# Two layer norms: feature sums moved from VectorE reductions to TensorE products, and a later start for GpSimd's residual passes

## Chip, cores and metric

The kernel runs on all 8 cores of one Trainium2 chip. Every core computes 64 of the 512 tokens. The metric is the device time of the slowest core in microseconds (us).

## What is computed

One block of a diffusion transformer on 512 tokens of width 2048, with 256 context tokens. Differential attention and a gated linear recurrence (eight heads each) are followed by an output projection and a feed-forward part of width 8192. The change lies in the last part:

```
def layer_norm(x, g, b):
    mu = jnp.mean(xf, axis=-1, keepdims=True)
    var = jnp.mean(jnp.square(xf - mu), axis=-1, keepdims=True)
    return (xf - mu) * lax.rsqrt(var + EPS) * g + b

def finish_layer(h, mixed, gt1, sh2, sc2, gt2, w_out, ...):
    y = mixed @ w_out
    h = layer_norm(ALPHA * h + gt1 * y, ln1_g, ln1_b)
    u = modulate(h, sh2, sc2)
    ff = jnp.square(jax.nn.relu(u @ w_ff1)) @ w_ff2
    return layer_norm(ALPHA * h + gt2 * ff, ln2_g, ln2_b)
```

All of it is float32. A weight chunk is split into a high part that TensorE multiplies at its fast rate and a low part that holds the rest.

## The kernel before, in words

**Weight chunks.** All weights of the last part come as chunks of 128 x 1024 floats (512 KB). SyncE issues the load of a chunk (L534) into one of 27 buffers (`rawb`, `raw`). ScalarE writes the high part into a ring of five slots `w` (L1034), VectorE writes the low part (L1339, "the split"), and TensorE multiplies both. The load that reuses a buffer waits for the split of the chunk 27 before it (`lo_ready`), and ScalarE's high part waits for TensorE to be done with the chunk five before it (`chunk_used`). The output projection takes 32 chunks, the feed-forward part 256. The latter has 16 blocks of 512 hidden features with 8 chunks for the first product (L998) and 8 for the second (L949). The first product of block b + 1 goes ahead of the second product of block b.

**The two norms.** Features lie on 128 partitions times 16 tiles, the core's 64 tokens along the free dimension, so `hacc` is 128 x 16 x 64. Norm 0 follows the output projection and norm 1 the feed-forward part. TensorE turns the projected rows in two halves of eight tiles (`turned`, L958, eight products of 64 columns and 16 instructions each). For each half VectorE multiplies by the gate, adds the residual and reduces over its eight tiles (`over_features`, L1800), the first half into `rstd` and the second into `sums`. TensorE adds the partitions up with products of a `ones` matrix (L963, L964). VectorE takes the mean off in one instruction (L1810), ScalarE squares in one (L1293), VectorE multiplies by the factor (L1812) and reduces the squares (L1800), and TensorE sums once more (L966). Then come the root on ScalarE (L1297) and the reciprocal on VectorE (L1818), and the result is finished in halves. In norm 0 two weight chunks are split by VectorE between the halves and one while the root is awaited. No further chunk is split until the norm is over.

**GpSimd's residual passes.** Norm 1 needs ALPHA times the result of norm 0. GpSimd makes it in `hacc` by three passes over 128 x 1024 (L694, L696, L698), which start when norm 0 has delivered `u_ready`, and are read by the first half of norm 1 (`skip_ready`, L1849).

An engine runs its instructions in program order. On TensorE the order at the end is `turned(1, 0)`, three chunks, `turned(1, 1)`, `norm(1)`.

Of the kernel before, what the change touches and what calls it, by code (L numbers as in the profile page):

```python
# [25 lines left out]
P = 128  # L26
# [92 lines left out]
def ada_turns(h, e):  # L119

    return (ADA_FIRST if h == 0 else ADA_LAST if h == HEADS - 1 else ADA_HEAD).count(e)


def ada_own(h, i):

    return int(h > 1 and i in ADA_OWN)


assert sum(ada_turns(h, e) for h in range(HEADS) for e in range(EVENTS)) + sum(ada_own(h, i) for h in range(HEADS) for i in range(OWN_CHUNKS)) + sum(ADA_STEPS.values()) == ADA_TURNS

X_MOD, X_HI, X_LO = 4, (6, 8, 10, 12), (7, 9, 11, 13)

# [39 lines left out]
def build(nc, xc, xt, xown, small, const, masks, wada_early, wada_late, wsmall, wown, wstream, out):  # L172
# [131 lines left out]
    assert cur[0] <= own_end  # L304
    cur[0] = tiny_place
    mean = sb("mean", [P, OWN])
    sums = sb("sums", [P, OWN])
    rstd = sb("rstd", [P, OWN])
    cur[0] = hg_place
    v = sb("v", [P, KT, OWN])  # L310
# [43 lines left out]
    def ps(name, cols):  # L354
# [18 lines left out]
        "y_full", "y_hi", "y_lo", "acc_taken", "o_full", "o_ready", "sq_ready", "ms_full", "root_ready", "scaled",  # L373
        "mix_hi", "mix_ready", "mask_loaded", "gks_zero", "lev_exp", "lev_sum", "lev_ready", "lev_full",
        "lev_taken", "qs_ready", "own_done", "q_turned", "qb_free", "gate_exp", "xo_loaded", "xo_scaled", "y_copied",
        "y_turned", "h_summed", "sq_summed", "ln_mean", "ln_centred", "ln_sq", "ln_var", "ln_std", "rstd_ready",
        "u_full", "u_hi", "u_ready", "skip_ready", "f1_ready", "f_full", "ff_ready", "fhi_ready", "f_ready",
        "out_ready", "out_stored")}
    raw_loaded = [nc.alloc_semaphore(f"raw_loaded{i}") for i in range(RAW_A + IN_PLACE)]
# [140 lines left out]
    with nc.Block() as block:  # L520
# [135 lines left out]
        def _(pool):  # L656
# [33 lines left out]
                    pool.tensor_tensor(qh, qh, total(lfo[d][:, :], l, 1 - q, d).to_broadcast([P, nb, m]), ALU.add).then_inc(S["lev_sum"], 1)  # L690

            pool.wait_ge(S["rstd_ready"], 1)
            pool.wait_ge(S["u_ready"], 2)
            pool.tensor_tensor(hacc[:, :, :], hacc[:, :, :], per_token(rstd[:, :]), ALU.mult)  # L694
            pool.drain()
            pool.tensor_tensor(hacc[:, :, :], hacc[:, :, :], per_feature(lnab[:, 2, :]), ALU.mult)  # L696
# [4 lines left out]
        def _(pe):  # L701
# [257 lines left out]
                ins.then_inc(S["y_turned"], 1)  # L959

            def norm(n):
                pe.wait_ge(S["h_summed"], 2 * n + 2)
                pe.matmul(tb[:, 0:OWN], ones[:, :], rstd[:, :], start=True, stop=False)  # L963
                pe.matmul(tb[:, 0:OWN], ones[:, :], sums[:, :], start=False, stop=True).then_inc(S["ln_mean"], 1)  # L964
                pe.wait_ge(S["sq_summed"], n + 1)
                pe.matmul(tb[:, OWN:2 * OWN], ones[:, :], sums[:, :], start=True, stop=True).then_inc(S["ln_var"], 1)  # L966

            pe.wait_ge(S["mix_ready"], 1)
            pe.wait_ge(S["acc_taken"], 4)
# [54 lines left out]
        def _(act):  # L1024
# [264 lines left out]
                    split_hi(m)  # L1289

            def norm(n):
                act.wait_ge(S["ln_centred"], n + 1)
                act.activation(u[:, :, :], hacc[:, :, :], ACT.Square).then_inc(S["ln_sq"], 1)  # L1293
                if n == 0:
                    split_hi(early[3])
                act.wait_ge(S["ln_var"], n + 1)
                act.activation(rstd[:, :], tb[:, OWN:2 * OWN], ACT.Sqrt, scale=2.0 ** -12 * P / D, bias=sm[:, 8:9]).then_inc(S["ln_std"], 1)  # L1297
# [34 lines left out]
        def _(dve):  # L1332
# [462 lines left out]
                dve.wait_ge(S["chunk_used"], chunks)  # L1795
                dve.tensor_copy(ybuf[:, 1536:2048], acc_all[:, 1536:2048]).then_inc(S["y_copied"], 1)

            def over_features(ap, into):

                return dve.tensor_reduce(into, ap.rearrange("p k n -> p n k"), AX.X, ALU.add)  # L1800

            def half_feature(ap):
                return ap.unsqueeze(2).to_broadcast([P, KT // 2, OWN])

            def norm(n, factor, offset, halves_done):

                dve.wait_ge(S["ln_mean"], n + 1)
                ts(mean[:, :], tb[:, 0:OWN], P / D, None, ALU.mult)
                dve.drain()
                tt(hacc[:, :, :], hacc[:, :, :], per_token(mean[:, :]), ALU.subtract).then_inc(S["ln_centred"], 1)  # L1810
                dve.drain()
                tt(v[:, :, :], hacc[:, :, :], per_feature(factor), ALU.mult)  # L1812
                dve.wait_ge(S["ln_sq"], n + 1)
                over_features(u[:, :, :], sums[:, :]).then_inc(S["sq_summed"], 1)
                if n == 0:
                    split_lo(splits(FF0)[2])
                dve.wait_ge(S["ln_std"], n + 1)
                dve.reciprocal(rstd[:, :], rstd[:, :]).then_inc(S["rstd_ready"], 1)  # L1818
                dve.drain()
                for i, t in enumerate(HALF_TILES):  # L1820
                    tt(v[:, t, :], v[:, t, :], rstd[:, :].unsqueeze(1).to_broadcast([P, KT // 2, OWN]), ALU.mult)
                    if n == 0 and i == 1:
                        hidden_low(0)
                    dve.drain()
                    tt(v[:, t, :], v[:, t, :], half_feature(offset[:, t]), ALU.add).then_inc(halves_done, 1)
# [8 lines left out]
            def projected(i):  # L1834
                t = HALF_TILES[i]
                dve.wait_ge(S["y_turned"], i + 1)
                tt(hacc[:, t, :], turned[:, t, :], half_feature(mod[:, 32 + 8 * i:40 + 8 * i]), ALU.mult)
                dve.drain()
                dve.wait_ge(S["xo_scaled"], 1)
                tt(hacc[:, t, :], hacc[:, t, :], xo[:, t, :], ALU.add)  # L1840
                dve.drain()
                over_features(hacc[:, t, :], sums[:, :] if i else rstd[:, :]).then_inc(S["h_summed"], 1)

            def expanded(i):
                t = HALF_TILES[i]
# [1 line left out]
                tt(u[:, t, :], turned[:, t, :], half_feature(mod[:, 80 + 8 * i:88 + 8 * i]), ALU.mult)  # L1847
                dve.drain()
                dve.wait_ge(S["skip_ready"], 1)  # L1849
                tt(hacc[:, t, :], hacc[:, t, :], u[:, t, :], ALU.add)  # L1850
                dve.drain()
                over_features(hacc[:, t, :], sums[:, :] if i else rstd[:, :]).then_inc(S["h_summed"], 1)

            projected(0)
            rows_copy(FF0)
# [134 lines left out]
```

## Time and profile before

| | |
|---|---|
| time of the runs, median (lowest to highest) | 1292.7 us (1292.12 to 1302.01) |
| the profiled execution | 1302.6 us |
| its span, slowest core (core 3) | 1300.9 us |
| spans of the cores | 1279.3 to 1300.9 us |
| busy: TensorE, VectorE, ScalarE, GpSimd | 85%, 79%, 52%, 5% |
| bytes moved over the span | 260 GB/s mean |

The profile is that of one execution on its slowest core. Its times begin at the core's first instruction, and the time of the execution is 1.7 us longer than the span. Norm 0 lies near 890 to 908 us, the feed-forward part from 905 to 1282 us, and norm 1 after it.

### The profile page before, as it was taken

The page shows a single profiled execution, that of the slowest core. Times are in us where ns is not written, and L with a number is a line of the kernel's source. Part 1 is how long each engine was busy: PE and PEld are TensorE (multiplying, and loading weights), DVE is VectorE, ACT ScalarE, POOL GpSimd, SP SyncE. Part 2 cuts the span into 40 slices and gives each one's busy share as a digit, 9 for nine tenths or more (in the row PEclk, how much of TensorE's full clock was granted, in tenths as well). Part 3 has the DMA queues.
Part 4 walks back from the last instruction along what each step waited for, and adds up shares of the span by engine and source line. Part 5 has one row for each costly group of instructions (what it writes and reads, how often), then busy time and mean ns, then how long its engine had stood idle before and what let it go on. Part 6 is the DMA issues. An engine that isn't in the chain of part 4 may idle for free.

```text
span 1300.9 us, 15002 instructions; the slowest of 8 cores (1279.3 to 1300.9 us)
## 1 busy us (share of the span) xinstructions
PE 1105.5 (85%) x5266; PEld 842.1 (65%) x5266; DVE 1027.0 (79%) x1398; ACT 672.6 (52%) x843; POOL 71.5 (5%) x66
## 2 busy tenths in 40 slices
PE   4777898999999999999789988785788988787775
PEld 1222587888888888887677876654556665554464
DVE  4787648787887888785898775698899998777877
ACT  3776534444353434423454432374587877666663
POOL 0322400000000000000050000000100000000000
PEclk8888999999999999999899999787899899889977
DMA  9999655877788787855555689987899999999992
GB/s 274 319 330 333 223 174 173 264 229 254 244 245 253 231 277 228 253 196 148 147 163 142 206 282 312 312 283 256 268 331 325 334 332 326 328 332 331 327 347 84
DMA packets 91929, 338.82 MB, mean 260 GB/s; under 512 B 10512, under 2 KB 11216, under 8 KB 87760
## 3 DMA queue, kind: packets, MB, share of 16 engines
q1 hardware_dynamic: 89136, 331.01, 79.5%
q10 hardware_dynamic: 2720, 6.85, 1.6%
q8 instruction: 43, 0.70, 0.2%
q14 instruction: 30, 0.25, 0.1%
HBM read 337.27 MB, written 0.56 MB: 260 GB/s over the span
## 4 chain that ended last, share of the span: by engine, by line
DVE 35%; DMA 31%; PE 14%; issue 9%; ACT 5%; DVEq 5%; SPq 0%; ACTq 0%; POOL 0%; POOLq 0%
DVE w L1339 17%; DMA rawb<-wstream 12%; DMA adab<-wada_late 11%; DVE adab L1663 5%; PE acc L750 4%; DMA raw<-wown 4%; ACT w L1034 3%; PE acc L949 3%; PE sc L889 2%; DMA xst<-xc 2%; DMA raw<-wstream 2%; DVE g L1523 1%; DVEq L1594 1%; PE sc L838 1%; PE tb L917 1%
## 5 line engine op out<-in xcount | busy, mean ns | idle before, releaser
L750 PE MATMUL acc<-x,w 128*128 128x512 f32 (+1 forms) x1920 | 368.7, 350 | 4.0 <-DVE w L1339 4.0
L1339 DVE TENSOR_TENSOR w<-rawb,w 128x1024 fp32r<-128x1024 f32 x268 | 320.7, 1241 | 51.6 <-ACT w L1034 49.9
L750 PEld LDWEIGHTS acc<-x,w 128*128 128x128 f32 x1920 | 307.7, 189 | 51.3 <-issue 4.3
L1034 ACT ACTIVATE w<-rawb 128x1024 fp32r<-128x1024 f32 x268 | 271.5, 1051 | 58.6 <-DMA rawb<-wstream 38.9
L1034 ACT ACTIVATE w<-raw 128x1024 fp32r<-128x1024 f32 (+1 forms) x144 | 150.3, 1049 | 203.3 <-DMA raw<-wstream 119.9
L1339 DVE TENSOR_TENSOR w<-raw,w 128x1024 fp32r<-128x1024 f32 (+1 forms) x144 | 173.6, 1216 | 61.4 <-ACT w L1034 60.9
L1663 DVE CUSTOM_DVE_ANT_0 adab<-adab,silrow 128x1024 f32<-128x1024 f32 x128 | 156.0, 1219 | 45.2 <-DMA adab<-wada_late 45.0
L998 PE MATMUL sc<-w,uhl 128*128 128x512 f32 x512 | 149.9, 436 | 22.4 <-DVE w L1339 9.5
L949 PE MATMUL acc<-w,fhl 128*128 128x512 f32 x512 | 145.0, 430 | 26.9 <-DVE w L1339 24.0
L998 PEld LDWEIGHTS sc<-w,uhl 128*128 128x128 f32 x512 | 99.5, 208 | 71.9 <-issue 32.8
L949 PEld LDWEIGHTS acc<-w,fhl 128*128 128x128 f32 x512 | 99.3, 205 | 65.6 <-ACT w L1034 28.0
L838 PE MATMUL sc<-w,silc 128*4 128x512 f32 x256 | 83.3, 467 | 45.3 <-DVE w L1421 44.2
L1421 DVE TENSOR_TENSOR w<-adar,w 128x1024 fp32r<-128x1024 f32 x64 | 77.1, 1233 | 31.8 <-ACT w L1063 31.8
L838 PEld LDWEIGHTS sc<-w,silc 128*4 128x4 f32 x256 | 21.1, 93 | 102.9 <-issue 62.1
L1063 ACT ACTIVATE w<-adar 128x1024 fp32r<-128x1024 f32 x64 | 64.7, 1049 | 38.4 <-DMA adar<-wada_early 29.4
L768 PE MATMUL qb<-w,x 128*128 128x384 f32 (+1 forms) x312 | 54.5, 317 | 6.1 <-ACT qc L1124 6.1
L768 PEld LDWEIGHTS qb<-w,x 128*128 128x128 f32 x312 | 49.1, 188 | 10.2 <-issue 8.5
L889 PE MATMUL sc<-dah,xk 128*128 128x512 f32 x168 | 45.1, 419 | 10.1 <-ACT xk L1160 7.5
L904 PE MATMUL acc<-w,w 128*128 128x256 f32 x256 | 40.0, 302 | 13.2 <-DVE w L1606 13.2
L949 PE MATMUL acc<-w,mix 128*128 128x512 f32 x128 | 38.5, 448 | 12.1 <-DVE w L1339 11.9
L904 PEld LDWEIGHTS acc<-w,w 128*128 128x128 f32 x256 | 35.6, 201 | 18.4 <-issue 15.1
L889 PEld LDWEIGHTS sc<-dah,xk 128*128 128x128 f32 x168 | 32.8, 203 | 18.4 <-issue 10.5
(237 smaller groups left out, 1060.3 us busy)
## 6 DMA issues: line engine op xcount, KB each, us to landing
rawb<-wstream SPq DMA_DIRECT2D x268, 512.0 KB, 18.4
adab<-wada_late SPq DMA_DIRECT2D x128, 512.0 KB, 5.1
raw<-wstream SPq DMA_DIRECT2D x99, 512.0 KB, 5.7
adar<-wada_early SPq DMA_DIRECT2D x32, 1024.0 KB, 9.7
raw<-wown SPq DMA_DIRECT2D x41, 512.0 KB, 5.5
xst<-xc ACTq DMA_DIRECT2D x16, 384.0 KB, 9.5
xkf<-xt SPq DMA_DIRECT2D x14, 384.0 KB, 4.9
mrow<-rows SPq DMA_DIRECT2D x16, 256.0 KB, 4.3
```

The costliest lines, as they stand in the source:

```text
L750: ins = pe.matmul(bank[:, lo:hi], w2[slot_of(n)][:, w, kk * P:(kk + 1) * P], x2[:, CK * j + kk, lo // OWN:hi // OWN, x, :], start=j == 0 a ...
L768: ins = pe.matmul(qb[:, P * (b0 - 3 * t):P * (b1 - 3 * t)], x2[:, t, A0 // OWN, :, :], w2[slot_of(n)][:, w, P * (b0 - first):P * (b1 - fir ...
L838: ins = pe.matmul(sc[0:4, g % 2 * 512:(g % 2 + 1) * 512], silc4[:, 2 * j + kk, :], w2[ada_ring_at(n) % RING_A][:, w, kk * 512:(kk + 1) * 512],
L889: ins = pe.matmul(bank, slab(i)[:, x, t * P:(t + 1) * P], maps[a][:, t, :], start=p == 0 and t == 0, stop=p == 2 and t == NT_TILES - 1)
L904: ins = pe.matmul(acc_all[:, 2 * HV * h:2 * HV * (h + 1)], y2[m % 2][:, h, :, :], w2[slot_of(n)][:, :, HV * h:HV * (h + 1)], start=i == 0 ...
L949: ins = pe.matmul(acc_all[:, col:col + 512], act, w2[slot_of(n)][:, w, b * 512:(b + 1) * 512], start=first and w == 0, stop=last and w == ...
L998: ins = pe.matmul(sc[:, 0:512], uhl[:, 2 * i + kk, :, :], w2[slot_of(n)][:, w, kk * 512:(kk + 1) * 512], start=i == 0 and kk == 0 and w == ...
L1034: act.activation(whi(slot)[:, 0:width(n)], buf[:, 0:width(n)], ACT.Copy).then_inc(S["hi_ready"], 1)
L1063: act.activation(whi(ada_ring_at(n) % RING_A), adar[t % 4][:, 2 * half:2 * half + 2, :].rearrange("p k n -> p (k n)"), ACT.Copy).then_inc( ...
L1339: tt(wlo(slot)[:, 0:w], raw_of(n)[0][:, 0:w], w2[slot].bitcast(f32)[:, 0, 0:w], ALU.subtract).then_inc(S["lo_ready"], 1)
L1421: tt(wlo(ada_ring_at(n) % RING_A), adar[t % 4][:, 2 * half:2 * half + 2, :].rearrange("p k n -> p (k n)"), w2[ada_ring_at(n) % RING_A].bit ...
L1663: dve.tensor_tensor_reduce(adab[b][:, :], adab[b][:, :], silrow[:, b * 1024:(b + 1) * 1024], 1.0, 0.0, ALU.mult, ALU.add, madd[:, t:t + 1] ...
```

## The change

The reductions on VectorE go. TensorE sums with `ones` products over all sixteen tiles of `hacc` and of the squares in `u`, 64 columns each, accumulated in `tb`. The products of each half wait for that half only. The mean is taken off in two halves, and ScalarE squares in two halves. GpSimd's three passes wait until TensorE has used all chunks ahead of the tenth block's first product (`ff1_chunk(9, 0)` is the 136th chunk of the feed-forward part).

```
+RESIDUAL_BLOCK = 9
...
             pool.wait_ge(S["rstd_ready"], 1)
-            pool.wait_ge(S["u_ready"], 2)
+            pool.wait_ge(S["chunk_used"], ff1_chunk(RESIDUAL_BLOCK, 0))
...
             def norm(n):
-                pe.wait_ge(S["h_summed"], 2 * n + 2)
-                pe.matmul(tb[:, 0:OWN], ones[:, :], rstd[:, :], start=True, stop=False)
-                pe.matmul(tb[:, 0:OWN], ones[:, :], sums[:, :], start=False, stop=True).then_inc(S["ln_mean"], 1)
-                pe.wait_ge(S["sq_summed"], n + 1)
-                pe.matmul(tb[:, OWN:2 * OWN], ones[:, :], sums[:, :], start=True, stop=True).then_inc(S["ln_var"], 1)
+                for i, tiles in enumerate(HALF_TILES):
+                    pe.wait_ge(S["h_added"], 2 * n + i + 1)
+                    for t in range(tiles.start, tiles.stop):
+                        ins = pe.matmul(tb[:, 0:OWN], ones[:, :], hacc[:, t, :], start=t == 0, stop=t == KT - 1)
+                ins.then_inc(S["ln_mean"], 1)
+                for i, tiles in enumerate(HALF_TILES):
+                    pe.wait_ge(S["ln_sq"], 2 * n + i + 1)
+                    for t in range(tiles.start, tiles.stop):
+                        ins = pe.matmul(tb[:, OWN:2 * OWN], ones[:, :], u[:, t, :], start=t == 0, stop=t == KT - 1)
+                ins.then_inc(S["ln_var"], 1)
...
             def norm(n):
-                act.wait_ge(S["ln_centred"], n + 1)
-                act.activation(u[:, :, :], hacc[:, :, :], ACT.Square).then_inc(S["ln_sq"], 1)
+                for i, t in enumerate(HALF_TILES):
+                    act.wait_ge(S["ln_centred"], 2 * n + i + 1)
+                    act.activation(u[:, t, :], hacc[:, t, :], ACT.Square).then_inc(S["ln_sq"], 1)
...
-                tt(hacc[:, :, :], hacc[:, :, :], per_token(mean[:, :]), ALU.subtract).then_inc(S["ln_centred"], 1)
+                for t in HALF_TILES:
+                    tt(hacc[:, t, :], hacc[:, t, :], mean[:, :].unsqueeze(1).to_broadcast([P, KT // 2, OWN]), ALU.subtract).then_inc(S["ln_centred"], 1)
                 dve.drain()
                 tt(v[:, :, :], hacc[:, :, :], per_feature(factor), ALU.mult)
-                dve.wait_ge(S["ln_sq"], n + 1)
-                over_features(u[:, :, :], sums[:, :]).then_inc(S["sq_summed"], 1)
...
-                tt(hacc[:, t, :], hacc[:, t, :], xo[:, t, :], ALU.add)
-                dve.drain()
-                over_features(hacc[:, t, :], sums[:, :] if i else rstd[:, :]).then_inc(S["h_summed"], 1)
+                tt(hacc[:, t, :], hacc[:, t, :], xo[:, t, :], ALU.add).then_inc(S["h_added"], 1)
...
-                tt(hacc[:, t, :], hacc[:, t, :], u[:, t, :], ALU.add)
-                dve.drain()
-                over_features(hacc[:, t, :], sums[:, :] if i else rstd[:, :]).then_inc(S["h_summed"], 1)
+                tt(hacc[:, t, :], hacc[:, t, :], u[:, t, :], ALU.add).then_inc(S["h_added"], 1)
```

## Rows read from the trace of the kernel before

**Rows 1.** The page's DMA line: busy tenths of the DMA engines in 40 slices.

```profile
DMA  9999655877788787855555689987899999999992
```

**Rows 2.** Chain of waits of core 3: start us, us, what.

```profile
1049.54 14.76 DVE w L1339 x13
...
1064.96 20.45 DMA rawb<-wstream
```

**Rows 3.** Busy time by stretch: stretch, us, engines, granted clock, DMA share, GB/s.

```profile
905.00:909.00 4.00, 3.48 (x8) 2.80 (x9) 3.21 (x5) 2.52 (x3) 1.21 (x1) 0.50 0.00 1
909.00:919.00 10.00, 5.98 (x20) 3.93 (x20) 10.00 (x5) 5.18 (x5) 7.45 (x3) 0.84 0.62 159
921.00:928.00 7.00, 5.22 (x19) 3.76 (x17) 4.85 (x5) 3.42 (x5) 0.00 (x0) 0.56 1.01 369
935.00:945.00 10.00, 7.83 (x36) 5.66 (x35) 8.50 (x10) 6.70 (x9) 0.00 (x0) 1.00 0.91 301
1064.00:1250.00 186.00, 148.46 (x537) 101.95 (x536) 151.62 (x145) 128.58 (x134) 0.00 (x0) 0.91 1.00 330
```

**Rows 4.** Timeline after norm 0, and L1339's durations within 908.9 to 917.7.

```profile
907.79 3.26 POOL L694 TENSOR_TENSOR hacc<-hacc,rstd 128x1024 f32<-128x1024 f32 x1 [222.27 <-DVE uhl L1830]
...
914.03 2.70 POOL L698 TENSOR_TENSOR hacc<-hacc,lnab 128x1024 f32<-128x1024 f32 x1
...
L1339 DVE TENSOR_TENSOR w<-rawb,w x3: 2919/2921/3430, 908.7 to 914.9; 128x1024 fp32r<-128x1024 f32 x3
...
917.74 6.89 DVE L1339 TENSOR_TENSOR w<-rawb,w 128x1024 fp32r<-128x1024 f32 x6
```

**Rows 5.** DMA issues and L1339's instructions from 1250 us to the end.

```profile
rawb<-wstream SPq DMA_DIRECT2D x7, 512.0 KB, 17.7
...
L1339 DVE TENSOR_TENSOR w<-rawb,w x20: 1214/1224/1227, 1249.6 to 1278.3; 128x1024 fp32r<-128x1024 f32 x20
```

**Rows 6.** Timeline of norm 0: second half turned, added, mean.

```profile
889.50 2.00 PE L958 MATMUL sc<-stack,ybuf 128*128 128x64 f32 x16 [0.92 <-DVE ybuf L1796]
...
893.23 0.69 DVE L1840 TENSOR_TENSOR hacc<-hacc,xo 128x512 f32<-128x512 f32 x1
...
896.22 0.23 DVE L1808 TENSOR_SCALAR mean<-tb 128x64 f32<-128x64 f32 x1 [1.21 <-PE tb L964]
```

**Rows 7.** Timeline of norm 1.

```profile
1283.33 2.00 PE L958 MATMUL sc<-stack,ybuf 128*128 128x64 f32 x16 [1.18 <-ACT ybuf L1273]
...
1286.13 0.69 DVE L1850 TENSOR_TENSOR hacc<-hacc,u 128x512 f32<-128x512 f32 x1
...
1289.12 0.23 DVE L1808 TENSOR_SCALAR mean<-tb 128x64 f32<-128x64 f32 x1 [1.21 <-PE tb L964]
1289.42 1.23 DVE L1810 TENSOR_TENSOR hacc<-hacc,mean 128x1024 f32<-128x1024 f32 x1
1290.68 1.06 ACT L1293 ACTIVATE u<-hacc 128x1024 f32<-128x1024 f32 x1 [7.40 <-DVE hacc L1810]
...
1291.88 1.86 DVE L1800 TENSOR_REDUCE sums<-u 128x64 f32<-128x1024 f32 x1
...
1293.79 0.69 PE L966 MATMUL tb<-sums,ones 128*128 128x64 f32 x2 [4.71 <-DVE sums L1800]
```

**Rows 8.** L1306, a ScalarE copy of half the size.

```profile
L1306 ACT ACTIVATE uhl<-v x2: 629/630/630, 904.1 to 906.3; 128x512 fp32r<-128x512 f32 x2
```

**Rows 9.** Timeline: two runs of 64-column products on TensorE.

```profile
739.84 3.68 PE L917 MATMUL tb<-stack,ybuf 128*128 128x64 f32 x32
...
836.90 6.92 PE L917 MATMUL tb<-stack,ybuf 128*128 128x64 f32 x32
```

**Rows 10.** Busy time and granted clock (third from the right) in three stretches.

```profile
837.00:843.80 6.80, 6.80 (x34) 6.80 (x33) 2.45 (x3) 0.00 (x0) 0.00 (x0) 0.50 0.99 337
1283.30:1285.40 2.10, 2.00 (x16) 1.86 (x16) 0.04 (x1) 0.00 (x0) 0.00 (x0) 1.00 0.00 0
1285.40:1289.20 3.80, 1.12 (x4) 0.93 (x4) 2.44 (x4) 0.00 (x0) 0.00 (x0) 0.53 0.00 0
```

More of the change, by code:

```diff
@@ L306, in build @@
     mean = sb("mean", [P, OWN])
-    sums = sb("sums", [P, OWN])
     rstd = sb("rstd", [P, OWN])
@@ L375, in build @@
         "lev_taken", "qs_ready", "own_done", "q_turned", "qb_free", "gate_exp", "xo_loaded", "xo_scaled", "y_copied",
-        "y_turned", "h_summed", "sq_summed", "ln_mean", "ln_centred", "ln_sq", "ln_var", "ln_std", "rstd_ready",
+        "y_turned", "h_added", "ln_mean", "ln_centred", "ln_sq", "ln_var", "ln_std", "rstd_ready",
         "u_full", "u_hi", "u_ready", "skip_ready", "f1_ready", "f_full", "ff_ready", "fhi_ready", "f_ready",
@@ L1796, in rows_copy @@
                 dve.tensor_copy(ybuf[:, 1536:2048], acc_all[:, 1536:2048]).then_inc(S["y_copied"], 1)
-            def over_features(ap, into):
-                return dve.tensor_reduce(into, ap.rearrange("p k n -> p n k"), AX.X, ALU.add)
             def half_feature(ap):
```

## Prediction

> **What bounds the kernel now.** I began with the page's slices, to see what is full while the changed code runs. The DMA engines are at nine tenths or more from slice 30 almost to the end [rows 1]. The chain of waits then says since when the loads set the end: until 1064 us it runs through VectorE's splits, and from 1064.96 us it goes from one load of weights to the next [rows 2]. In the stretch from there to 1250 us the DMA share is 1.00 at 330 GB/s, while VectorE is busy for 151.62 of 186 us [rows 3]. A chunk of 512 KB (524 kB) takes 524 / 330 = 1.59 us at that rate, and a split takes 1.22 us. So the feed-forward part ends when the stream of loads ends, and what happens at its start counts only as far as it leaves the stream idle. The reader should then look at the stretches at the start. From 905 to 909 us the share is 0.00, from 909 to 919 us 0.62 at 159 GB/s, then 1.01 [rows 3]. All 27 buffers are full there, and a load starts only when a split frees a buffer. An idle microsecond of the stream here is one at the end, because the bytes left are the same. So two stretches matter: norm 0 with the splits behind it, which delays the stream, and norm 1, which is the end of the kernel itself with nothing beside it.
>
> **GpSimd's passes leave the start.** The three passes lie between 907.79 and 914.03 + 2.70 = 916.73 us. The three splits that run beside them take 3.43, 2.92 and 2.92 us. Before and after them a split takes 1.22 us, and six in a row 6.89 us [rows 4]. The loss of VectorE is 3.43 + 2.92 + 2.92 - 3 x 1.22 = 5.6 us. What does the stream lose? With no passes the first split ends at 908.8 as now, and the splits then come faster than one in 1.59 us, so the fourth chunk could start 3 x 1.59 us later, at 913.5. Today the fourth split ends at 914.9 + 2.92 = 917.8 us. That gives 4.3 us, the lower bound. The upper bound comes from the bytes: (330 - 159) x 10 us and (330 - 301) x 10 us are missing in two stretches [rows 3], together 2.0 MB or 6.1 us at 330 GB/s. It is high, as the stream made up a part at 369 GB/s in 921 to 928. I take 5.6 us, the price on VectorE, which lies between the two: -5.6 us.
>
> **GpSimd's passes arrive in the tenth block.** Their price on VectorE is the same 5.6 us, if they hold up splits as they do now. The 136 chunks ahead of them are used near 1095 us (the stream left the backlog at 1064, and the blocks last 16 x 1.59 = 25 us each). There VectorE has 186 - 151.62 = 34.4 us idle in 186 us [rows 3] to take it up. The cover of the stream is larger: from 1250 us on VectorE has 20 splits to make and SyncE 7 loads to issue, so 13 chunks are issued and not yet split [rows 5], of 27 possible. VectorE would have to fall back by another 14 chunks, 22 us of stream, before a load waits. Without that cover it would cost the 5.6 us. I take 0. Only GpSimd waits at the new place, nothing is queued behind the passes, and their reader, norm 1, comes over 150 us later. No DMA is queued on that engine.
>
> **Price of a `ones` product.** Each one is two instructions with 64 columns and a float32 weight load, the shape of L917 and L958. Two runs of 32 such instructions took 3.68 and 6.92 us [rows 9], the second one at a granted clock of 0.50, 1.2 GHz [rows 10]; so 0.115 us an instruction at full and 0.216 us at half clock. A sum over 16 tiles is 32 instructions, 3.7 or 6.9 us, eight tiles 1.85 or 3.45 us, and some 0.2 us pass until the last result is out.
>
> **Mean of norm 0.** The second turning ends at 889.50 + 2.00 = 891.5, and the first eight products follow, beside VectorE's work on the second half. That is added at 893.23 + 0.69 = 893.9. The mean starts now at 896.22 [rows 6]. At full clock the second eight run from 893.95 to 895.8, and the mean starts at 896.0: -0.2 us. At half clock all 32 take from 891.5 to 898.4 and the mean starts near 898.7: +2.4 us. I take -0.2, since before 891.5 the products stand close together.
>
> **Mean of norm 1.** The turning ends at 1285.33, the second half is added at 1286.82, and the mean starts now at 1289.12 [rows 7]. At full clock the first eight last until 1287.2, the second until 1289.0, the mean starts at 1289.2: +0.1 us. At half clock they end at 1292.2, so +3.3 us. The clock is 1.00 in 1283.3 to 1285.4 and 0.53 in the next 3.8 us, where TensorE was busy for only 1.12 us [rows 10]; with the products behind the turning it is busier, and I take the middle, +1.7 us.
>
> **Variance, in both norms.** Now 5.36 us pass from the start of the mean (1289.12) to the end of the last product (1293.79 + 0.69) [rows 7]; norm 0 repeats it. After the change: 0.30 us to the start of the subtraction, 0.69 us for its first half (a half-size instruction such as the 0.69 us add in rows 7), 0.63 us for the first half's square [rows 8], 0.1 us between them, then the 32 instructions and 0.2 us. The second subtraction and square lie beside the first eight products, and the multiplication by the factor lies beside all of them. At full clock this is 5.6 us, +0.2; at half clock 8.8 us, +3.5. So what ends last is no longer the reduction (1.86 us) but TensorE. Before this sum TensorE is idle for some 1.7 us while it waits for mean, subtraction and square, and in the stretch 1285.40 to 1289.20 an idle time of that kind went with the fall to 0.53 [rows 10]. Nothing shown says whether the clock has fallen before the sum or falls within it; I take the middle, +1.8 us in each norm.
>
> **A rule weighed.** The products have 64 columns and back-to-back weight loads, and 6.8 us of them without a gap stayed at 0.50 [rows 10]. "TensorE: Matmul & The Clock Gate" of the Trainium skill (Part 1) says that the throttled state is the default and that activity releases it. By that rule alone the denser sums would run at full clock and the two norms would cost together +0.3 us; by the row they don't win the clock back once it has fallen.
>
> **Sum.** On the profiled execution of 1302.6 us: -5.6 (passes leave) + 0 (passes arrive) - 0.2 + 1.7 (means) + 1.8 + 1.8 (variances) = -0.5 us, 1302.1 us. The bounds are -6.1 + 0.3 = -5.8 us and -4.3 + (2.4 + 3.3 + 3.5 + 3.5) = +8.4 us. The profiled execution lies 10 us above the median of the runs, so the difference is carried over: 1292.7 - 0.5 = 1292.2 us. The reductions that leave VectorE (1.86 us here) give back nothing beyond this: in norm 0 it waits for the root afterwards, and splits that it could make sooner are not in its order.
>
> **Rivals.**
> - **The sums run at full clock.** Then the norms cost +0.3 us and the total is -5.3 us, 1287.4 us. For it: the clock is 1.00 in the turning just ahead [rows 10]. Against it: the idle time between mean and variance. This is also where the rule named above leads. Chance 0.22.
> - **The sums run at half clock, slower than before.** TensorE's 64-column products take 6.9 us a sum. The cost is 12.7 us against 5.6 us of gain, +7.1 us, 1299.8 us. It decides from the point at which more than about 45% of the extra time for half clock is paid (5.6 of 12.7). For it: the clock had fallen by 1285.4, before any sum [rows 10], and did not rise over 6.8 us of such products. Chance 0.15.
> - **The move of the passes brings nothing.** If the stream were held up in the tenth block as at the start, the 5.6 us are paid there and +5.1 us remain: 1297.8 us. For it: the two engines would hold each other up there as now. Against it: 13 of 27 buffers in hand [rows 5]. Chance 0.10. "SBUF — State Buffer" of the Trainium skill (SBUF: two separate sides) has VectorE and GpSimd share one port pair, which an instruction holds until it ends. The three splits beside three passes agree with that (2.92 us each, a pass of 2.70 us), and by it the splits of the tenth block are held up too.
>
> **How the numbers follow.** The forecast, half of the extra time paid, has 0.48; 0.05 is left for what I don't see. All cases lie within 13 us of 1292.7, the 1% which a measurement of this kernel can tell from no change. The range reaches from the first rival, 1287.4 less 0.9 us for the scatter of the runs, to the second, 1299.8: 1286.5 to 1300. Within 1%: 0.92. Faster by over 1% would need more than twice the largest gain: 0.03. Slower by over 1% needs the second rival and a run in the upper part of the scatter shown: 0.05.
>
> **What would show it.** Right: the splits after norm 0 take 1.22 us each while GpSimd is idle; the share of the DMA engines is above 0.9 from about 911 us on; GpSimd's passes lie near 1090 us with three splits of about 2.9 us beside them and no drop of the DMA share there; VectorE ends the first run of splits some 5 us sooner after norm 0. In the norms the 32 instructions of a variance take between 3.7 and 6.9 us with a granted clock between 0.5 and 1. Wrong: a DMA share below 1 near the passes, a sum at 3.7 us in both norms (then the time is near 1287), or both sums at 6.9 us (then near 1300). The prediction would also be wrong if the stream ran slower once it starts earlier, since its rate may depend on the other cores: it was 369 GB/s after the gap and 330 in the long stretch [rows 3].

## The result and the profile after

The changed kernel takes 1299.03 us (median of 20 runs, 1293.77 to 1310.76), the kernel before beside it 1296.24 us (20 runs, 1291.57 to 1355.52). The ratio is 1.0038, 95% interval 1.002 to 1.0056: 4.9 us slower, with an interval of 2.6 to 7.3 us. Forecast were 0.5 us less, so the direction was wrong. In some executions of every kernel the cores of one die run at a lower granted clock and end last; the ratio leaves such executions out, and on the other chips of the experiments most executions were of that kind, so there medians of one group are compared, and for the second group also cores 0 to 3 alone.

The profiled execution took 1304.0 us with a span of 1301.9 us on core 2. Its stretches (stretch, us, TensorE, its weight loads, VectorE, ScalarE, GpSimd, granted clock, DMA share, GB/s) answer to [rows 3] and [rows 10]:

```profile
895.70:902.70 7.00, 7.00 (x32) 6.87 (x32) 2.31 (x2) 1.46 (x2) 0.00 (x0) 0.50 0.68 260
905.00:909.00 4.00, 1.96 (x5) 1.58 (x6) 3.12 (x5) 1.83 (x3) 0.00 (x0) 0.50 0.00 2
...
911.00:919.00 8.00, 6.02 (x26) 4.69 (x25) 8.00 (x8) 7.26 (x8) 0.00 (x0) 0.99 0.86 261
919.00:935.00 16.00, 14.77 (x70) 11.30 (x70) 14.15 (x16) 10.49 (x12) 0.00 (x0) 1.00 0.99 325
...
1088.00:1098.00 10.00, 5.11 (x19) 3.10 (x17) 10.00 (x5) 5.89 (x6) 7.90 (x3) 0.88 1.02 326
...
1279.80:1286.60 6.80, 6.80 (x33) 6.68 (x32) 1.38 (x2) 0.00 (x0) 0.00 (x0) 0.50 0.00 0
1288.50:1295.40 6.90, 6.90 (x32) 6.82 (x32) 1.11 (x1) 0.46 (x1) 0.00 (x0) 0.50 0.00 0
```

Two things are to be seen. Behind norm 0 the stream of loads is at 0.86 and then 0.99, where it had been at 0.62 (the prediction's sign was above 0.9 from the start); beside the passes in the tenth block (1088 to 1098 us) it stays at 1.02. And in three of the four sums of this core, TensorE is busy all the time at half clock.

The splits (here L1346) show the same. This is their line from 908 to 921 us, the first part of it to be compared with [rows 4]:

```profile
L1346 DVE TENSOR_TENSOR w<-rawb,w x11: 1214/1217/1225, 909.1 to 920.9; 128x1024 fp32r<-128x1024 f32 x11
```

Not one of eleven is held up. The first ten splits in a row end 5.6 us sooner after their start than in the kernel before, whose line (core 3) stands first here:

```profile
907.56 17.06 DVE L1339 TENSOR_TENSOR w<-rawb,w 128x1024 fp32r<-128x1024 f32 x10
...
909.08 11.44 DVE L1346 TENSOR_TENSOR w<-rawb,w 128x1024 fp32r<-128x1024 f32 x10
```

In the tenth block the slowest takes 3.41 us:

```profile
L1346 DVE TENSOR_TENSOR w<-rawb,w x6: 1212/2069/3407, 1086.4 to 1097.7; 128x1024 fp32r<-128x1024 f32 x6
```

The timeline of norm 1 answers to [rows 7]:

```profile
1277.90 2.00 PE L959 MATMUL sc<-stack,ybuf 128*128 128x64 f32 x16 [1.18 <-ACT ybuf L1279]
...
1279.73 6.93 PE L966 MATMUL tb<-hacc,ones 128*128 128x64 f32 x32
...
1286.70 0.23 DVE L1811 TENSOR_SCALAR mean<-tb 128x64 f32<-128x64 f32 x1 [5.31 <-PE tb L966]
1287.00 1.29 DVE L1814 TENSOR_TENSOR hacc<-hacc,mean 128x512 f32<-128x512 f32 x2
...
1288.41 7.09 PE L971 MATMUL tb<-u,ones 128*128 128x64 f32 x32 [1.75 <-ACT u L1300]
1295.54 0.31 ACT L1304 ACTIVATE rstd<-tb,sm 128x64 f32<-128x64 f32 x1 [6.58 <-PE tb L971]
```

From the last turning's start to the root it takes 17.6 us; in the kernel before it took 11.2. On most other cores the sum of the mean was not slow. On core 1 of the same execution the same products run at full clock, and only the squares' sum at half:

```profile
1268.43 2.00 PE L959 MATMUL sc<-stack,ybuf 128*128 128x64 f32 x16 [1.18 <-ACT ybuf L1279]
1270.27 3.74 PE L966 MATMUL tb<-hacc,ones 128*128 128x64 f32 x32
1275.75 7.09 PE L971 MATMUL tb<-u,ones 128*128 128x64 f32 x32 [1.75 <-ACT u L1300]
```

So I read the same stretches on all eight cores of every profile. Each is the difference of two start times in the timeline: A, norm 0, second turning to mean; B, norm 0, mean to root; C, root of norm 0 to the first split behind the norm; D, that split to the third turning (the stream); E, norm 1, last turning to mean; F, norm 1, mean to root (the start of each). The last column, T, goes from the start of A to the last instruction. Medians of the eight cores in us, lowest and highest in brackets where they differ by more than 1 us:

| kernel | A | B | C | D | E | F | T |
|---|---|---|---|---|---|---|---|
| before | 6.7 | 5.41 | 5.93 | 369.0 (367.0 to 370.0) | 5.79 | 5.40 | 411.1 (410.1 to 414.0) |
| changed | 6.8 (6.6 to 8.3) | 8.83 | 6.28 | 361.3 (359.6 to 362.8) | 5.61 (two at 8.8, 9.3) | 8.78 | 411.0 (409.0 to 414.6) |
| e1, passes only | 6.7 | 5.41 | 5.93 | 364.6 (363.0 to 365.6) | 5.79 | 5.40 | 406.4 (405.9 to 407.9) |
| e2, sums only | 6.7 (6.7 to 8.7) | 8.83 | 6.28 | 370.2 (369.0 to 371.6) | 6.95 (four at 8.3 to 9.0) | 8.83 | 421.8 (419.0 to 425.4) |
| e3, filled | 7.1 (6.7 to 8.2) | 6.23 (5.5 to 9.4) | 6.28 | 364.1 (362.8 to 365.4) | 5.61 | 5.53 | 408.0 (405.7 to 410.4) |
| e4, halves reduced | 6.7 | 4.45 | 7.51 | 363.9 (362.5 to 365.7) | 5.79 | 4.42 | 406.2 (404.2 to 407.4) |
| e5, mean by products | 7.3 (6.6 to 8.5) | 5.41 | 6.28 | 364.2 (363.3 to 364.8) | 5.61 (two at 9.2) | 5.40 | 408.0 (405.7 to 410.4) |
| e6, changed again | 8.3 (6.7 to 9.3) | 8.83 | 6.28 | 364.7 (363.0 to 365.3) | 5.61 (one at 8.5) | 8.82 | 414.6 (412.9 to 416.5) |
| e7, split later | 6.7 | 4.45 | 6.38 | 365.2 (364.8 to 367.1) | 5.79 | 4.42 | 405.6 (404.9 to 407.4) |
| e8, nine passes | 6.8 | 5.41 | 5.93 | 364.5 (362.4 to 366.4) | 5.79 | 5.40 | 406.1 (404.1 to 407.9) |
| e9, wide products | 6.7 | 6.25 | 6.59 | 364.2 (362.6 to 365.2) | 5.79 | 6.25 | 408.7 (406.5 to 411.6) |

The repeats e10, e11 and e12 have T at 405.6, 407.0 and 408.0 us. What lies ahead of A is code that the change leaves alone, and it scatters: in the profile of the changed kernel it takes 868.3 to 887.3 us, in that of the kernel before 869.1 to 889.5, and both times the core that ended last had the longest. So a time, which is that of one core, can lie some us beside what the stretches say.

### The profile page after: what moved, and what is told of

It is laid out like the page before. It is cut to its first block, busy times and chain, and to the rows that moved or that the text cites. A ratio compares the mean times of both kernels' runs of the same rounds, so it can differ in the third digit from the quotient of the medians.

```text
span 1301.9 us, 15228 instructions; the slowest of 8 cores (1280.1 to 1301.9 us)
## 1 busy us (share of the span) xinstructions
PE 1125.1 (86%) x5382; PEld 868.6 (67%) x5382; DVE 1018.9 (78%) x1394; ACT 672.2 (52%) x845; POOL 69.0 (5%) x66
## 4 chain that ended last, share of the span: by engine, by line
DVE 32%; DMA 29%; PE 21%; issue 8%; ACT 5%; DVEq 4%; POOL 1%; SPq 0%; ACTq 0%; POOLq 0%
DVE w L1346 17%; DMA rawb<-wstream 12%; PE acc L751 9%; DMA adab<-wada_late 8%; DVE adab L1670 4%; ACT w L1040 4%; PE sc L890 3%; DMA raw<-wstream 3%; DMA xst<-xc 3%; DMA raw<-wown 2%; PE acc L950 2%; DVE g L1530 1%; PE tb L971 1%; DVEq L1601 1%; PE tb L918 1%
## 5 line engine op out<-in xcount | busy, mean ns | idle before, releaser
L1346 DVE TENSOR_TENSOR w<-rawb,w 128x1024 fp32r<-128x1024 f32 x268 | 319.7, 1240 | 45.0 <-ACT w L1040 43.4
L1346 DVE TENSOR_TENSOR w<-raw,w 128x1024 fp32r<-128x1024 f32 (+1 forms) x144 | 173.6, 1215 | 58.2 <-ACT w L1040 57.8
L1004 PE MATMUL sc<-w,uhl 128*128 128x512 f32 x512 | 146.4, 428 | 22.4 <-DVE w L1346 9.7
```

What stands on the lines that cost most here:

```text
L1004: ins = pe.matmul(sc[:, 0:512], uhl[:, 2 * i + kk, :, :], w2[slot_of(n)][:, w, kk * 512:(kk + 1) * 512], start=i == 0 and kk == 0 and w == ...
L1346: tt(wlo(slot)[:, 0:w], raw_of(n)[0][:, 0:w], w2[slot].bitcast(f32)[:, 0, 0:w], ALU.subtract).then_inc(S["lo_ready"], 1)
```

## The experiments

They ran in three groups on other chips, slower than the first, with the kernel before at a median of 1334.33 us (e1 to e4), 1343.20 us (e5 to e8) and 1338.56 us (e9 to e12). Only e1 has an interval, so a difference of one or two us between two kernels is not shown. For cores 0 to 3 of the second group I took the median span of the four in each execution, and the median of that over the executions: 1291.9 us before, 1289.9 in e5, 1295.7 in e6, 1286.2 in e7 and 1286.7 in e8.

**e1, the passes alone.**

```
 kernel before:
-            pool.wait_ge(S["u_ready"], 2)
+            pool.wait_ge(S["chunk_used"], ff1_chunk(9, 0))
```

> The kernel before with one edit: GpSimd's three passes wait for the tenth block, the norms keep VectorE's reductions. Theory A (the passes' start next to norm 0 was worth 5.6 us or more of the stream of loads, and the sums of products give it all back): the stretch from the first split behind norm 0 to the third turning shrinks from 369 us to about 361 us on all cores, as it did in the changed kernel, and the time is 5.6 to 7.7 us below before, a ratio of 0.994 to 0.996. Rival B (the move of the passes brings little, the loss of the changed kernel is small and lies in the norms): ratio 0.999 to 1.001, the stretch above 367 us.

Measured: 1330.46 us against 1334.33, ratio 0.9948 (0.9904 to 0.9993). D is 364.6 us, 4.4 us below the profile of before and 5.6 us below e2 of the same chip. The splits behind norm 0 (core 6) are not held up:

```profile
934.16 11.55 DVE L1339 TENSOR_TENSOR w<-rawb,w 128x1024 fp32r<-128x1024 f32 x10
```

Theory A holds for the passes: rival B wanted D above 367 us. D did not reach the 361 us that I had expected from the changed kernel's profile, and by the medians the gain is 3.9 us, less than the 5.6 to 7.7 expected.

**e2, the sums alone.**

```
 changed kernel:
-            pool.wait_ge(S["chunk_used"], ff1_chunk(RESIDUAL_BLOCK, 0))
+            pool.wait_ge(S["u_ready"], 2)
```

> The changed kernel with one edit undone: GpSimd's passes start when norm 0 is over, as before. Theory A: the stretch is back at 369 us, each variance takes 8.8 us from the start of the mean to the root instead of 5.4 us, and the time is 7 to 11 us above before, a ratio of 1.0055 to 1.0085. Rival B: ratio 1.003 to 1.005, the same as the changed kernel, since the passes make no difference.

Measured: 1346.98 us, 12.6 us above before (ratio of the medians 1.0095), above the expected 7 to 11. D is back at 370.2 us with held-up splits and a starved stream (core 7, the line of the splits from 940 to 955 us, and the stretches from 941):

```profile
L1346 DVE TENSOR_TENSOR w<-rawb,w x4: 1218/2920/3447, 944.9 to 952.3; 128x1024 fp32r<-128x1024 f32 x4
```

```profile
941.00:945.00 4.00, 2.13 (x5) 1.75 (x6) 3.12 (x6) 2.00 (x3) 0.00 (x0) 0.50 0.00 2
945.00:955.00 10.00, 6.12 (x20) 4.01 (x19) 10.00 (x4) 6.34 (x7) 8.68 (x3) 0.84 0.47 139
```

The first ten splits take 17.08 us there, against 11.55 in e1 on the same chip:

```profile
944.91 17.08 DVE L1346 TENSOR_TENSOR w<-rawb,w 128x1024 fp32r<-128x1024 f32 x10
```

Core 7 was the slowest core of that execution (1345.2 us). Against the kernel before its norms cost -0.1 (A) + 3.4 (B) + 0.35 (C) + 3.2 (E) + 3.4 (F) = 10.3 us. Rival B has fallen.

**e3 and e12, TensorE kept busy.** Products that nobody reads go into a free bank ahead of the last turning of each norm and between its two sums.

```
 changed kernel:
+            def fill(count):
+                for i in range(count):
+                    pe.matmul(qb[:, :], mix[:, 0, :, :], mix[:, 0:4, :, :], start=True, stop=True)
...
                 ins.then_inc(S["ln_mean"], 1)
+                fill(6)
...
+            fill(4)
             turned(0, 1)
...
+            fill(4)
             turned(1, 1)
```

> The changed kernel with products of 512 columns added on TensorE that nobody reads, into a free bank: four ahead of the last turning of each norm, where TensorE waits for the copied rows, and six between the sum of the mean and the sum of the squares, where it waits for ScalarE. Theory A (the sums are slow only because TensorE's clock is at 1.2 GHz when they run): the granted clock stays at 1.00 through both sums, a sum of 32 instructions takes 3.7 us instead of 6.9, the variance 5.6 to 6.0 us instead of 8.8, the mean of norm 1 is about 5.6 us on all cores, and the time is 5 to 7.5 us below before, ratio 0.994 to 0.996. Rival C (the sums are slow because of their weight loads, whatever the clock): the variance stays at 8.8 us or longer, as the added products come on top, ratio 1.004 or above.

> The kernel of e3 once more. Theory A, by the terms that e3's trace showed (stream -5.6, variance of norm 0 +0.8 with up to +4 on single cores, behind its root +0.35, variance of norm 1 +0.1, mean of norm 0 +0.4 to +1.4, mean of norm 1 -0.2 us): -4 us where the counted core has the usual terms, and -1 us where it has the longest ones, ratio 0.997 to 0.999, behind e1. If the clock explained less than that: the ratio of the changed kernel, 1.003 to 1.005.

Measured: e3 1332.91 us, 1.4 us below before; e12 1337.94, 0.6 us below before. In norm 1 all 16 cores of the two profiles have E at 5.61 and F at 5.53 or 5.54 us. TensorE's timeline of norm 1 on core 1 of e3, and its granted clock in the second sum:

```profile
1294.38 1.07 PE L965 MATMUL qb<-mix 128*128 128x512 f32 x4
1295.71 2.00 PE L959 MATMUL sc<-stack,ybuf 128*128 128x64 f32 x16 [0.27 <-ACT ybuf L1287]
1297.55 3.74 PE L971 MATMUL tb<-hacc,ones 128*128 128x64 f32 x32
1301.09 1.63 PE L965 MATMUL qb<-mix 128*128 128x512 f32 x6
1303.03 3.79 PE L977 MATMUL tb<-u,ones 128*128 128x64 f32 x32 [0.31 <-ACT u L1308]
```

```profile
1303.10:1306.70 3.60, 3.60 (x32) 3.58 (x32) 1.13 (x1) 0.48 (x1) 0.00 (x0) 1.00 0.00 0
```

The same 32 instructions take 3.79 us instead of 7.09, with more work around them, so rival C has fallen: the clock makes the difference. In norm 0 filling helped less (B at 6.23 us, where 5.6 to 6.0 were expected). There TensorE waits for the second half's addition too, and on 12 of the 16 cores the clock fell during the mean's sum. On nine of these it was back at 1.00 before the squares' sum or in its first 1.1 us, behind the six wide products; core 3 of e3 is one of them, with the stretches before and after the rise:

```profile
899.63 3.50 PE L971 MATMUL tb<-hacc,ones 128*128 128x64 f32 x16 [0.82 <-DVE hacc L1850]
902.89 2.91 PE L965 MATMUL qb<-mix 128*128 128x512 f32 x6
905.60 4.20 PE L977 MATMUL tb<-u,ones 128*128 128x64 f32 x32
```

```profile
905.70:906.60 0.90, 0.90 (x7) 0.90 (x5) 0.90 (x2) 0.68 (x1) 0.00 (x0) 0.50 0.07 27
906.80:909.70 2.90, 2.90 (x27) 2.86 (x26) 0.42 (x1) 0.00 (x0) 0.00 (x0) 1.00 0.42 83
```

On three it stayed down through the whole squares' sum (B at 9.39 us), as on core 1 of e3:

```profile
905.69 1.95 PE L971 MATMUL tb<-hacc,ones 128*128 128x64 f32 x16
908.47 2.81 PE L971 MATMUL tb<-hacc,ones 128*128 128x64 f32 x16 [0.83 <-DVE hacc L1850]
911.04 2.91 PE L965 MATMUL qb<-mix 128*128 128x512 f32 x6
913.74 6.92 PE L977 MATMUL tb<-u,ones 128*128 128x64 f32 x32
```

Both gains fell short of what was expected (5 to 7.5 us in e3, 1 to 4 in e12) and of the some 4 us that the median terms give. A single core with B at 9.39 us pays 4 us, and the slowest core counts: in the profile of e12 it was such a core, in that of e3 it was not. T is 1.6 us above e1's in e3 and 2.4 above e10's in e12.

**e4 and e11, halves without products.** Late passes, subtraction and squares in halves, VectorE reduces each half.

```
 e1:
...
-                tt(hacc[:, :, :], hacc[:, :, :], per_token(mean[:, :]), ALU.subtract).then_inc(S["ln_centred"], 1)
+                for t in HALF_TILES:
+                    tt(hacc[:, t, :], hacc[:, t, :], mean[:, :].unsqueeze(1).to_broadcast([P, KT // 2, OWN]), ALU.subtract).then_inc(S["ln_centred"], 1)
+                for i, t in enumerate(HALF_TILES):
+                    dve.wait_ge(S["ln_sq"], 2 * n + i + 1)
+                    over_features(u[:, t, :], sums[:, :] if i else sums2[:, :]).then_inc(S["sq_summed"], 1)
                 dve.drain()
                 tt(v[:, :, :], hacc[:, :, :], per_feature(factor), ALU.mult)
-                dve.wait_ge(S["ln_sq"], n + 1)
-                over_features(u[:, :, :], sums[:, :]).then_inc(S["sq_summed"], 1)
...
```

> The late passes with the subtraction and the squares in halves, but VectorE reduces the squares of each half (two reductions of 128x512 as they come, the multiplication by the factor behind them) and TensorE adds two products; the mean is as before. Theory A: from the mean to the root 4.4 us instead of 5.4 us; in norm 0 VectorE's one split then lies ahead of the reciprocal and takes most of it back, in norm 1 about 0.7 us remain. With the late passes 6 to 8.5 us below before, ratio 0.9935 to 0.9955, at or below the kernel that only moves the passes. Rival B: ratio 0.999 to 1.000.

> The kernel of e4 once more beside e1: variance 4.4 us in both norms, in norm 0 the reciprocal waits for VectorE's split; 0.7 to 1 us below e1, so 5 to 8 us below before, ratio 0.994 to 0.9965. If the halves bring nothing: the ratio of e1.

Measured: e4 1328.70 us, 5.6 us below before and 1.8 below e1; e11 1332.38, 6.2 us below before and 0.2 below e10. e4 stayed just short of the 6 us expected, and e11 short of the 0.7 us below e10. B and F are 4.4 us as expected. But in norm 0 C is 7.51 us, where e1 has 5.93, so B and C together are 0.6 us longer than in e1. There the reciprocal waits for the split; this is core 1 of e4:

```profile
904.52 1.23 DVE L1820 TENSOR_TENSOR v<-hacc,lnab 128x1024 f32<-128x1024 f32 x1 [0.45 <-issue]
905.66 1.22 DVE L1343 TENSOR_TENSOR w<-rawb,w 128x1024 fp32r<-128x1024 f32 x1
906.80 0.54 DVE L1824 RECIPROCAL rstd<-rstd 128x64 f32<-128x64 f32 x1
```

The 1 us of norm 1 cannot be told from the scatter of the medians.

**e5, only the mean by products.** In the changed kernel the variance is back to one subtraction, one square, VectorE's reduction and one product.

```
 changed kernel, TensorE's part of the variance:
-                for i, tiles in enumerate(HALF_TILES):
-                    pe.wait_ge(S["ln_sq"], 2 * n + i + 1)
-                    for t in range(tiles.start, tiles.stop):
-                        ins = pe.matmul(tb[:, OWN:2 * OWN], ones[:, :], u[:, t, :], start=t == 0, stop=t == KT - 1)
-                ins.then_inc(S["ln_var"], 1)
+                pe.wait_ge(S["sq_summed"], n + 1)
+                pe.matmul(tb[:, OWN:2 * OWN], ones[:, :], sums[:, :], start=True, stop=True).then_inc(S["ln_var"], 1)
...
```

> The changed kernel with only the mean summed by 32 products; the variance is back to one subtraction, one square, VectorE's reduction and one product. The late passes stay. Theory A (the losses are two variances of 3.4 us each, and means that run at half clock on some cores): from mean to root 5.4 us, the mean of norm 1 at 5.6 us on most cores and near 9 us on some, the time 3 to 6 us below before, ratio 0.9955 to 0.998. Rival D (the means cost as much as the variances): ratio 1.000 or above.

Measured: 1341.30 us, 1.9 us below before, just short of the range's end. It is 7.7 us below e6, the changed kernel on the same chip (5.8 on cores 0 to 3, and 6.6 by T), which fits two variances of 3.4 us each. Rival D has fallen. The remaining distance to e8, 3.8 us (3.2 on cores 0 to 3, 1.9 by T), goes with the means and C, in which the two kernels differ.

**e6, the changed kernel again.**

> The changed kernel itself, on the chip of the other experiments of this call. Theory A by its terms: -5.6 to -7.7 us for the stream, +6.8 us for the two variances, +0.4 us behind the root of norm 0, and up to +3.4 and +1.7 us where the clock falls before a mean; as the slowest core is counted, most of these last: +2 to +6 us, ratio 1.001 to 1.005.

Measured: 1349.02 us, 5.8 us above before, ratio of the medians 1.0043, as expected. On cores 0 to 3 it is 3.8 us above before.

**e7, the split moved out of the norm.**

```
 e4:
-                if n == 0:
-                    split_lo(splits(FF0)[2])
...
-            for m in splits(FF0)[3:]:
+            for m in splits(FF0)[2:]:
                 split_lo(m)
```

> The late passes and VectorE's reductions of the squares in halves, as in e4, with the one split that VectorE makes in norm 0 moved behind the norm, where it no longer holds up the reciprocal. Theory A: variance 4.4 us in both norms, in norm 0 the reciprocal 0.35 us behind the start of the root, the first weight product of the feed-forward part 1.5 to 2 us earlier than in e1; the time 6.5 to 9 us below before and 1 to 2 us below e1, ratio 0.993 to 0.995. Rival: the split that comes later starves TensorE and frees its buffer later, and the 1 us is lost again, the same ratio as e1.

Measured: 1339.75 us, 3.5 us below before (runs from 1334.55 to 1345.38), not the 6.5 to 9 us expected. B + C + D is 376.0 us, against 375.8 in e8. So what B gained in norm 0 is not there at the third turning, as the rival said. Its time lies 2.3 us above e8's, but T lies 0.5 us below, and so do cores 0 to 3 (1286.2 against 1286.7): the 2.3 us are not in what the edit touches.

**e8, nine passes instead of three.**

```
 e1:
+            for i in range(6):
+                pool.tensor_tensor(v[:, :, :], hacc[:, :, :], per_feature(lnab[:, 2, :]), ALU.mult)
+                pool.drain()
```

> The kernel that only moves the passes (e1), with six more passes over 128x1024 ahead of the three in the tenth block, whose result nobody reads; nine passes instead of three, so VectorE should lose near 17 us there. Theory A (the cover is 14 chunks, 22 us of stream): the DMA share stays at 1.00 beside them and the time is that of e1, within 1 us, ratio 0.994 to 0.996. Rival E (what VectorE loses there is lost at the end): 11 us above e1, ratio 1.002 to 1.004.

Measured: 1337.47 us, 5.7 us below before (5.2 on cores 0 to 3), and D is 364.5 us, as in e1. GpSimd's timeline and the stretches beside it, on core 6:

```profile
1127.81 16.13 POOL L695 TENSOR_TENSOR v<-hacc,lnab 128x1024 f32<-128x1024 f32 x6 [409.51 <-PE acc L952]
1144.08 3.19 POOL L697 TENSOR_TENSOR hacc<-hacc,rstd 128x1024 f32<-128x1024 f32 x1
```

```profile
1120.00:1140.00 20.00, 15.06 (x48) 10.71 (x48) 18.50 (x13) 12.24 (x13) 11.62 (x5) 0.76 1.01 338
1144.00:1169.00 25.00, 20.66 (x64) 14.37 (x64) 23.49 (x18) 14.17 (x16) 8.59 (x3) 0.70 1.00 330
1169.00:1200.00 31.00, 28.66 (x116) 20.40 (x115) 29.50 (x29) 23.76 (x26) 0.00 (x0) 0.92 1.01 325
```

VectorE is behind and catches up until 1200 us, and the stream stays at 1.00. Rival E has fallen, and with it the third rival of the prediction.

**e9, wide products.** The squares' sum in one product of 512 columns for each half and a reduction by VectorE out of the bank, with late passes.

```
 e1, TensorE's part:
+                for i, t in enumerate(HALF_TILES):
+                    pe.wait_ge(S["ln_sq"], 2 * n + i + 1)
+                    ins = pe.matmul(qb[:, :], ones[:, :], u[:, t, :], start=i == 0, stop=i == 1)
+                ins.then_inc(S["sq_summed"], 1)
...
 VectorE's part:
+                dve.wait_ge(S["sq_summed"], n + 1)
+                over_features(qb[:, :].rearrange("p (k n) -> p k n", n=OWN), sums[:, :]).then_inc(S["ln_var"], 1)
```

> Late passes, mean as before. The squares' sum is moved to TensorE in another form: one product of 512 columns for each half, both accumulated in one bank, and one VectorE reduction of that bank over its eight tiles, from which ScalarE takes the root. Theory A (a sum of narrow products pays for 32 weight loads at 1.2 GHz): four instructions at half clock take 3.4 us instead of 6.9, the reduction 1.0 us; from mean to root 6.2 to 6.6 us against 5.4 before and 8.8 in the changed kernel; the time 3 to 5 us below before, ratio 0.996 to 0.998. Rival F (the columns cost, not the loads): the four instructions take 6.9 us too and mean to root is above 9.5 us, ratio above 1.002.

Measured: 1337.36 us, 1.2 us below before and 4.8 above e10, where 3 to 5 us below before were expected; by T it is 3.1 us above e10. On core 6, in norm 1, with the granted clock of the sum:

```profile
1321.88 3.78 PE L967 MATMUL qb<-u,ones 128*128 128x512 f32 x4 [1.75 <-ACT u L1296]
1325.70 0.69 DVE L1803 TENSOR_REDUCE sums<-qb 128x64 f32<-128x512 f32 x1 [2.62 <-PE qb L967]
```

```profile
1321.90:1325.60 3.70, 3.70 (x4) 1.15 (x4) 1.18 (x1) 0.53 (x1) 0.00 (x0) 0.50 0.00 0
```

The same columns take 3.78 us in 4 instructions and 7.09 in 32, both at a granted clock of 0.50, so rival F has fallen. Weight loads were busy for 1.15 of 3.70 us here, and for 6.82 of 6.90 us in the last stretch of the changed kernel's profile. F is 6.25 us, in the expected range, and still longer than the 5.40 us with VectorE's reduction.

**e10, the passes alone again.**

> The kernel of e1 once more, for a closer ratio and as the mate of the others on this chip. Theory A: stretch from the first split to the third turning 361 to 365 us, 4 to 7 us below before, ratio 0.9945 to 0.997. Rival B: 0.999 to 1.001.

Measured: 1332.56 us (1330.13 to 1334.06), 6.0 us below before, D 363.6 us, as expected.

## Why the prediction was wrong

**What bounds the kernel, and the passes at their old place: right.** The splits behind norm 0 are back at 1.22 us and the stream is fuller behind them. The term was -5.6 us. D differs by 5.6 us between e1 and e2 on one chip, and the times of e1, e8 and e10 lie 3.9, 5.7 and 6.0 us below before. The share of 0.86 from 911 to 919 us is a little below the sign of 0.9.

**The passes at their new place: right.** The splits beside them take 3.4, 2.92 and 2.92 us on all eight cores, as at the old place, the DMA share stays full, and the term was 0. Six more passes cost nothing either.

**Variance, in both norms: this step failed.** The prediction bounded the term at +0.2 and +3.5 us and took "the middle, +1.8 us in each norm", on the ground that nothing shown said where in the sum the clock falls. All eight cores paid the upper end or nearly so, in both norms: B and F are 3.4 us longer (medians 8.83 and 8.78 us, the lowest 8.37), so the two terms together were 3.2 us too low. In the changed kernel the turning and the mean's products keep TensorE busy, then it is idle for 1.75 us while mean, subtraction and square are made, and the clock is at 0.50 for nearly the whole sum. In the 48 sums of squares of the changed kernel, e2 and e6 the clock was at 0.50 from the start or fell in the first 0.7 us, and it rose in none, as it had not in the products of [rows 10]. With a fall that early there is no middle; the value should have been the upper end. e3 shows that the clock is the cause: with the gap filled F is 5.53 us.

**Mean of norm 1: a mean of two values, and no core has it.** The term was +1.7 us. Measured are 5.61 us (-0.2) on most cores and 8.3 to 9.3 us (+2.5 to +3.5) on the others: two of eight in the changed kernel, four in e2, one in e6. The clock decides it by the moment at which it falls, and that differs from core to core. Since the time is that of the slowest core, a long value on one core can count for all: it was so on core 2 after the change and on core 7 in e2, but in the profiles of e5 and e6 the slowest core had the short one.

**Mean of norm 0: the term of -0.2 us was too low.** It is -0.1 us on four cores, up to +1.6 on the others (median +1.6 in e6), where the clock fell within the sum.

**A term that was missing.** C is 6.28 instead of 5.93 us in the changed kernel, e2, e3 and e5. VectorE stands still for 0.43 us between two instructions of the norm, put down to "issue"; in the kernel before and e1 it doesn't. The first two lines are of the kernel before (core 3), the last two of the changed one (core 2):

```profile
902.62 0.69 DVE L1821 TENSOR_TENSOR v<-v,rstd 128x512 f32<-128x512 f32 x1
903.39 0.69 DVE L1825 TENSOR_TENSOR v<-v,lnab 128x512 f32<-128x512 f32 x1
...
903.79 0.69 DVE L1823 TENSOR_TENSOR v<-v,rstd 128x512 f32<-128x512 f32 x1
904.91 0.69 DVE L1827 TENSOR_TENSOR v<-v,lnab 128x512 f32<-128x512 f32 x1 [0.43 <-issue]
```

In e4 and e7 such a pause of 0.45 us lies ahead of the factor's multiplication. These kernels differ in the instructions of VectorE, but what makes the pause was not tried.

**The sum.** With the terms as measured: -5.6 + 3.4 + 3.4 + 0.35 - 0.2 (E) = +1.4 us, up to +1.7 more by A and +3.7 more by E on a core that meets the fallen clock. The ratio gives +4.9 us (2.6 to 7.3), e6 +5.8 us. That 1299.03 us still lies within 1286.5 to 1300 us is owed to the width of the range, whose upper end was the second rival's time. For the variances this is the mechanism of the second rival, sums at half clock (+7.1 us, chance 0.15), which had both means at half on every core as well. The same on one chip, e6 against e8: the norms cost 8.5 us by T, 9.0 us on cores 0 to 3 and 11.5 us by the medians of the time, where the rival had 12.7.

**The rules weighed.** The first rival, sums at full clock, fell: no core has B or F below 8.3 us in the changed kernel. In it the clock did not come back in any sum of squares; in e3 and e12 it came back on nine of twelve cores, behind the wide products. "TensorE: Matmul & The Clock Gate" of the Trainium skill (Part 1) has activity release the throttle. The nine cores of e3 and e12 agree with it; the narrow products do not, as TensorE was busy for all of 6.90 us at 0.50 in the last sum, and here the measurement decides. The splits beside a pass took 2.9 to 3.4 us at the old and the new place. That agrees with the port pair that is held for a whole instruction in "SBUF — State Buffer" of the Trainium skill (SBUF: two separate sides).

**What stays open.** D is 361.3 us in the first chip's profile of the changed kernel, 7.7 us less than before; the other chips show 5.6. I have one profile of the kernel before and can't say how much of that is the chip or the execution. By T the changed kernel is level with the one before (411.0 against 411.1 us), and 3.2 us longer on the slowest cores (414.6 against 411.4), while the ratio says 4.9. And e3, e7 and e12 gained 2 to 3 us less than the medians of their stretches say; single slow cores explain a part in e12, and for the rest there is only the scatter ahead of A and the executions of which no trace is kept.

## What to carry to other kernels

Where TensorE's short products alternate with waits for other engines, cost them by rows at 1.2 GHz, and where a clock decides between two values take one of them, not the middle, and remember that the slowest core counts. Many narrow products pay for their weight loads: at 1.2 GHz 1024 columns cost 7.1 us in 32 instructions and 3.8 us in four, against 1.9 us for VectorE's reduction. Judge the parts of a change apart: the late passes alone are worth 5.6 us, and the kernel with only these is the best one with a measured interval (0.9948, 0.9904 to 0.9993); with the squares reduced in halves (e4, e11) it stands level or 2 us lower.

## What the runs showed of the hardware

- The granted clock fell earlier on some cores than on others for the same instructions: in norm 1 the mean's 32 products took 3.74 us on core 1 and 6.93 us on core 2 of one execution.
- Filling an idle 1.75 us with six 512-column products (1.63 us) halved the time of the next 32 instructions, from 7.09 to 3.79 us.
- VectorE's reduction of 128x512 took 0.69 us from the accumulator bank and 1.01 us from SBUF, with the same order of elements, in norm 1 of e9 (128x1024 from SBUF took 1.86 us [rows 7]).
- Three splits beside GpSimd's three passes took 3.4, 2.92 and 2.92 us on all eight cores, next to norm 0 (before, e2) as in the tenth block (changed kernel, e1), against 1.22 us alone. A split that was already running when the first pass began took its 1.22 us. Nine passes in a row (e8) had nine such splits beside them and cost the kernel nothing.
